# Transposing the attention probabilities and the middle activations on VectorE in 32x32 squares

**Profile.** One profiled execution on the slowest core, in us unless ns is written; L12 is line 12 of the kernel. 1 busy time (PEld: TensorE's weight loads), 2 busy tenths in 40 slices (PEclk: granted clock), 3 DMA queues, 4 the chain that ended last, 5 costly groups with the idle time before them and its releaser, 6 DMA issues.

```text
span 262.0 us, 5245 instructions; the slowest of 8 cores (260.2 to 262.0 us)
## 1 busy us (share of the span) xinstructions
PE 257.3 (98%) x2112; PEld 249.9 (95%) x2112; DVE 158.9 (61%) x410; ACT 81.4 (31%) x143; POOL 6.6 (3%) x22
## 2 busy tenths in 40 slices
PE   8989999999999999999999999999999999999995
PEld 8979999999999999999999999999999999999994
DVE  1550287755946451412123278888888888888784
ACT  2373215542511712111111373134133223403400
POOL 0000000000300000000002200000000000000000
PEclk9999999999999999999999999999999999999999
DMA  5999999999999989799999997999999999991002
GB/s 148 310 309 361 312 344 343 259 308 334 341 341 335 294 296 278 261 240 274 351 337 346 328 331 247 348 318 328 334 345 332 354 321 318 314 365 57 3 0 80
DMA packets 18647, 74.97 MB, mean 286 GB/s; under 512 B 1472, under 2 KB 1984, under 8 KB 18624
## 3 DMA queue, kind: packets, MB, share of 16 engines
q1 hardware_dynamic: 18624, 74.64, 86.5%
HBM read 74.11 MB, written 0.52 MB: 285 GB/s over the span
## 4 chain that ended last, share of the span: by engine, by line
PE 92%; DMA 5%; SPq 2%; issue 0%; DVE 0%
PE psum L837 71%; PE psum L1013 12%; PE psum L901 5%; DMA ring<-in_w_u 5%; SPq L366 1%; PE psum L884 1%; PE psum L849 1%; PE psum L956 0%; PE psum L968 0%; PE psum L934 0%; PE psum L914 0%; PE psum L1002 0%; SPq L373 0%; PE psum L919 0%; DVE scratch L821 0%
## 5 line engine op out<-in xcount | busy, mean ns | idle before, releaser
L837 PEld LDWEIGHTS psum<-scratch,ring 128*128 128x128 f32 x704 | 81.7, 190 | 1.6
L837 PE MATMUL psum<-scratch,ring 128*128 128x130 f32 x704 | 82.0, 274 | 0.0
L837 PE MATMUL psum<-h,ring 128*128 128x130 f32 (+1 forms) x640 | 76.7, 276 | 1.1 <-DMA ring<-in_w_u 1.1
L837 PEld LDWEIGHTS psum<-h,ring 128*128 128x128 f32 x640 | 73.8, 191 | 1.7 <-DMA ring<-in_w_u 1.5
L438 ACT ACTIVATE scratch<-psum,const_sb 128x130 f32<-128x130 f32 (+1 forms) x25 | 9.3, 374 | 51.8 <-PE psum L837 51.8
L564 DVE TENSOR_TENSOR split_lo<-ring,split_hi 128x2048 fp32r<-128x2048 f32 x11 | 25.1, 2284 | 0.0
L541 ACT ACTIVATE parts_hi<-scratch 128x128 fp32r<-128x128 f32 x22 | 6.8, 310 | 51.4 <-DVE scratch L810 51.4
L751 DVE TENSOR_TENSOR scratch<-psum,scratch 128x130 f32<-128x130 f32 x16 | 4.7, 293 | 29.6 <-PE psum L837 29.1
L432 ACT ACTIVATE split_hi<-ring 128x2048 fp32r<-128x2048 f32 x11 | 20.9, 1897 | 0.0
L1013 PE MATMUL psum<-split_hi,parts_hi 128*128 128x512 f32 (+1 forms) x46 | 19.3, 421 | 0.0
L1013 PE MATMUL psum<-split_lo,parts_hi 128*128 128x512 f32 (+1 forms) x46 | 17.8, 387 | 0.0
(11 more groups left out here) (142 smaller groups left out, 285.7 us busy)
## 6 DMA issues: line engine op xcount, KB each, us to landing
ring<-in_w_up SPq DMA_DIRECT2D x22, 1024.0 KB, 9.8
ring<-in_w_down SPq DMA_DIRECT2D x11, 1024.0 KB, 10.7
ring<-in_w_ga SPq DMA_DIRECT2D x8, 768.0 KB, 20.8
ring<-in_w_gc SPq DMA_DIRECT2D x8, 768.0 KB, 7.6
ring<-in_w_gb SPq DMA_DIRECT2D x8, 768.0 KB, 5.9
ring<-in_w_a SPq DMA_DIRECT2D x5, 1024.0 KB, 21.6
ring<-in_w_out SPq DMA_DIRECT2D x4, 1024.0 KB, 8.8
ring<-in_w_kq SPq DMA_DIRECT2D x5, 512.0 KB, 8.8
```

The lines of the kernel that those rows point to most:

```text
L837: mm = pe.matmul(bank(z % 4, width), ring[:, n % RING, at + k * P:at + (k + 1) * P], moving[:, k, first:first + width], start=k == 0, stop ...
```

**Starting point.**

- profiled execution: 263.93 us, span 262.0 us on its slowest core
- span of the cores: 260.2 to 262.0 us
- TensorE (PE): 257.3 us busy, 98%
- VectorE (DVE): 158.9 us busy, 61%
- ScalarE (ACT): 81.4 us busy, 31%
- GpSimd (POOL): 6.6 us busy, 3%
- chain that ended last: PE 92%, DMA 5%, SP queue 2%
- granted TensorE clock: 1.0 on all cores

**Reference program.**

```python
def hybrid_layer(x, ...):                      # x: (1, 1024, 1024) float32
    h = rmsnorm(x, mix_norm_g)
    z = h @ w_in + b_in
    a_b, a_c, a_h, q, k, v, s_u, s_v, gate = jnp.split(z, SPLIT_POINTS, axis=-1)
    y_a = a_b * causal_dwconv(a_c * a_h, conv_a_w)
    y_b = sliding_window_attention(q, k, v, q_norm_g, k_norm_g, attn_sink)
    y_c = spatial_gating(gelu(s_u), gelu(s_v), sgu_norm_g, sgu_w, sgu_b)
    proj = einsum('bsnc,ncd->bsnd', stack([y_a, y_b, y_c], axis=2), w_branch)
    merged = sum(sigmoid(gate) * proj, axis=2)
    x = x + merged @ w_out                     # the middle activations, x1 in the kernel
    hf = rmsnorm(x, ffn_norm_g)
    up = causal_dwconv(hf @ w_up, conv_f_w)    # width 3, 2 * 2816 columns
    g, val = jnp.split(up, 2, axis=-1)
    return x + (silu(g) * val) @ w_down
# attention: p = softmax with a sink over a band of 128 keys; o = p @ v
```

**Patch.** ScalarE's two copies and TensorE's two groups of transposes go, and so does the identity matrix that they used. VectorE transposes 32x32 squares from SBUF to SBUF instead. For the probabilities, each of the first four blocks of branch c is followed by four transposes of 32 partitions by 256 elements (and, in the first of them, four more of 32 by 64); the attention product comes after block 5 of branch c instead of after block 4, and the copy of its result after block 6 instead of after block 5. For x1, the first half of the features is turned behind the blocks 4 to 7 of the output projection, and the second half in the steps 1, 3, 5 and 7 of the up stage, each time in four transposes of 32 partitions by 128 elements.

```diff
                 sigmoid(Z_GC, i, KD)
-                if i == 3:
-                    act.wait_ge(probs_turned, 1)
-                    act.activation(probs_t, banks(4, TILES * P), ACT.Copy).then_inc(probs_t_ready, 1)
             for i in range(KD):
                 sigmoid(Z_GB, i, 2 * KD)
...
             act.wait_ge(x1_summed, 1)
             act.activation(rms_x1[:, :], bank(4, W), ACT.Sqrt, bias=eps[:, :], scale=1.0 / D).then_inc(x1_rooted, 1)
-            act.wait_ge(x1_turned, 1)
-            act.activation(x1_rows[:, :], banks(6, D), ACT.Copy).then_inc(x1_rows_ready, 1)
-
             split_down(0)
...
+            turned = probs_t.rearrange("p (a b) -> p a b", b=P)
+
+            def turn_probs(step):
+
+                dve.wait_ge(probs_ready, 1)
+                rows = slice(step * SQUARE, (step + 1) * SQUARE)
+                for quadrant in range(P // SQUARE):
+                    keys = slice(quadrant * SQUARE, (quadrant + 1) * SQUARE)
+                    dve.transpose(turned[keys, 0:8, rows], tiles[rows, 0:8, keys]).then_inc(probs_t_ready, 1)
+                    if step == 0:
+                        dve.transpose(turned[keys, 8:TILES, rows], tiles[rows, 8:TILES, keys]).then_inc(probs_t_ready, 1)
+
             def attention_out():
...
                 merge(Z_GC, i, KD)
-                if i == 5:
+                if i < P // SQUARE:
+                    turn_probs(i)
+                if i == 6:
                     attention_out()
             for i in range(KD):
                 merge(Z_GB, i, 2 * KD)
...
+            def turn_x1(half, step):
+
+                first = half * KD // 2
+                dve.wait_ge(*read_of(Z_OUT + first + KD // 2 - 1))
+                for quadrant in range(P // SQUARE):
+                    feats, tokens = (slice(n * SQUARE, (n + 1) * SQUARE) for n in (quadrant, step))
+                    rows = x1_rows[tokens, first * P:(first + KD // 2) * P].rearrange("p (k f) -> p k f", k=KD // 2)
+                    dve.transpose(rows[:, :, feats], x1[feats, first:first + KD // 2, HALO + step * SQUARE:HALO + (step + 1) * SQUARE]
+                                  ).then_inc(x1_rows_ready, 1)
...
                 dve.tensor_scalar(x1_g[:, i, :], x1[:, i, :], col(C_FFN + i), None, ALU.mult).then_inc(x1_gained, 1)
+                if i >= KD // 2:
+                    turn_x1(0, i - KD // 2)
...
                 if r % 2 == 0:
                     split_down(r // 2)
+                elif r < 8:
+                    turn_x1(1, r // 2)
                 dve.wait_ge(conv_done, 2 * r + 2)
...
-            dve.wait_ge(x1_rows_ready, 1)
+            dve.wait_ge(x1_rows_ready, 2 * (P // SQUARE) ** 2)
...
-            def turn_probs():
-                pe.wait_ge(probs_ready, 1)
-                pe.wait_ge(ident_in, 16)
-                for t in range(TILES):
-                    cols = slice(t * P, (t + 1) * P)
-                    mm = pe.transpose(banks(4, TILES * P)[:, cols], probs[:, cols], ident)
-                mm.then_inc(probs_turned, 1)
-
             def attend():
 
-                pe.wait_ge(probs_t_ready, 1)
+                pe.wait_ge(probs_t_ready, (P // SQUARE) ** 2 + P // SQUARE)
                 pe.wait_ge(v_ready, 2)
...
                 product(Z_GC + 2 * i + 1, y_c, tiles=KB, ready=lambda k: (y_c_ready, k + 1))
-                if i == 2:
-                    turn_probs()
-                if i == 4:
+                if i == 5:
                     attend()
...
                 product(Z_OUT + i, merged, ready=lambda k: (merge_add, KD + k + 1))
-            for i in range(KD):
-                pe.wait_ge(*read_of(Z_OUT + i))
-                mm = pe.transpose(banks(6, D)[:, i * P:(i + 1) * P], x1[:, i, HALO:W], ident)
-            mm.then_inc(x1_turned, 1)
...
             last = range(FF_TILES - 2, FF_TILES)
-            pe.wait_ge(x1_rows_ready, 1)
```

More of the change, by code:

```diff
@@ L40 @@
 TILES = 10
+SQUARE = 32
 BLOCK = KD * P
@@ L54 @@
 C_CONVF = C_HEADS + P
-C_IDENT = C_CONVF + 2 * FF_TILES * 3
-N_CONST = C_IDENT + P
+N_CONST = C_CONVF + 2 * FF_TILES * 3
 Z_Q, Z_U, Z_A, Z_K, Z_GA, Z_GC, Z_GB, Z_OUT, Z_UP = 0, 4, 8, 20, 21, 37, 53, 69, 77
@@ L218, in bias @@
             return col(C_BIAS + BIAS_OF[z0] + i)
-        ident = const_sb[:, C_IDENT:C_IDENT + P]
         head_ones = const_sb[:, C_HEADS:C_HEADS + P]
@@ L230, in hybrid_layer @@
         xp_in = sem("xp_in")
-        ident_in = sem("ident_in")
+        conv_in = sem("conv_in")
         out_done = sem("out_done")
@@ L276, in hybrid_layer @@
         probs_ready = sem("probs_ready")
-        probs_turned = sem("probs_turned")
         probs_t_ready = sem("probs_t_ready")
@@ L286, in hybrid_layer @@
         x1_gained = sem("x1_gained")
-        x1_turned = sem("x1_turned")
         x1_rows_ready = sem("x1_rows_ready")
@@ L380, in _ @@
                     sp.dma_start(sgu_wt_sb[:, :, :], sgu_wt).then_inc(sgu_wt_in, 16)
-                    sp.dma_start(const_sb[:, C_CONVF:N_CONST], const[:, C_CONVF:N_CONST]).then_inc(ident_in, 16)
+                    sp.dma_start(const_sb[:, C_CONVF:N_CONST], const[:, C_CONVF:N_CONST]).then_inc(conv_in, 16)
                 if STREAM[n] == ("ga", 1):
@@ L790, in _ @@
             stepped(dve.tensor_scalar(rs_x1[:, 0:HALO], rs_x1[:, 0:HALO], col(C_MASK), None, ALU.mult))
-            dve.wait_ge(ident_in, 16)
+            dve.wait_ge(conv_in, 16)
             for r in range(FF_TILES):
@@ L1135 @@
             conv_a, np.tile(a["q_norm_g"][0], 2)[:, None], np.tile(a["k_norm_g"][0], 2)[:, None],
-            a["sgu_norm_g"][0].reshape(SG, P).T, sink, np.full((P, 1), float(core > 0), f), heads_of, conv_f, np.eye(P, dtype=f),
+            a["sgu_norm_g"][0].reshape(SG, P).T, sink, np.full((P, 1), float(core > 0), f), heads_of, conv_f,
         ], axis=1)
```

**After the run.** Change in run time: +0.98%.

The change makes the kernel slower: 266.89 us median (263.78 us before, same session), ratio 1.0098 with a 95% interval of 1.0076 to 1.012. A second set of runs on another chip gave 266.86 us against 264.12 us, ratio 1.0095 (1.0073 to 1.0118). One execution of the first set took 290.41 us with a lowered clock on two cores; it is not in the ratio.

The account below looks back on a forecast made before the run. The prediction took TensorE to bound the kernel, busy 257.3 of 262.0 us. Against 1.97 us saved, a stall gives back about 1.4 to 2.0 us, net between -0.6 and 0: 263.5 us, range 262.3 to 265.6 us.

Parts of the forecast that it names:

- TensorE loses 1.97 us of transposes; if nothing else moved, that much would be saved: On the chain that ended last, eighteen transposes leave TensorE: 1.09 us for the probabilities and 0.88 us for x1.
- The turn of the probabilities costs nothing in VectorE's waits, and the attention product can come a block later: Between merges, about 7 us of small transposes fit VectorE's 29.6 us idle; the later attention product stays ahead of its user.
- Half of the x1 turn also fits into the waits of the output projection: In the output projection, VectorE's waits were to take half of the x1 transposes; no separate size was given.
- A transpose of 32x128 starts 0.21 to 0.25 us after the one before, so sixteen are 3.4 to 4.0 us: In the up stage, sixteen VectorE transposes for the other half of x1 were priced at 3.4 to 4.0 us.
- About 0.5 us of the sixteen hides in the gap between the last tap of the convolution and the product of the gates: In the up stage, about 0.5 us of the transposes was to hide under the drain before the product of the gates.
- About 1.3 us is absorbed by VectorE's idle time: In the up stage, idle time was to absorb some 1.3 us, leaving 1.6 to 2.2 us VectorE delay at the last tile.
- A slack of at most 0.24 us at the last tile, then TensorE stalls: At the end, act_lo was ready at most 0.24 us before TensorE used it; the stall gives back about 1.4 to 2.0 us.
- At 0.35 us a transpose the time would be 265.4 us: Strongest way to the other side: up-stage transposes at 0.35 us cost 5.6 us, last tile 3.8 us late, about 265.4 us.

**Why the prediction was wrong.**

The main cause of the loss is VectorE in the up stage. It was already full there: its chain of 22 steps took 103.61 us, in which it stood idle ahead of the 44 new products for 1.2 us in all. The change put sixteen transposes of 32x128 into that chain, which became 107.2 us long on every core and set the end. With those sixteen left out the kernel took 262.36 us against 264.09 us before; with them it took 266.89 us against 263.78 us.

Point by point:

- **TensorE loses 1.97 us of transposes; if nothing else moved, that much would be saved.** The two groups were 1.09 and 0.88 us on the chain that ended last. The probabilities' 1.09 us was gained in full: from the first merge of branch c to the first x1 addition the kernel needed 41.15 us instead of 42.24, and with the probabilities' part alone the mean span of a core fell from 261.26 to 260.13 us. Of the 0.88 us of x1 only 0.50 arrived.
- **The turn of the probabilities costs nothing in VectorE's waits, and the attention product can come a block later.** Right. Sixteen transposes of 435 ns and four of 193 ns are 7.7 us, put where the merges still waited 20.6 us in sum.
- **Half of the x1 turn also fits into the waits of the output projection.** Wrong, by a small sum. A block took TensorE 1.79 us, while two operations and four transposes took VectorE 1.98 us. The last x1 addition came 0.44 us later after the first one (12.98 us, was 12.54). Behind the last addition the square root of the norm waited 0.95 us for a sum from TensorE before the change; after it, it follows ScalarE's table load of 1.28 us directly, so that this path was 0.94 us shorter. Of the 0.88 us saved on TensorE, 0.50 us were left when the up stage began.
- **A transpose of 32x128 starts 0.21 to 0.25 us after the one before, so sixteen are 3.4 to 4.0 us.** This step failed, and it is the largest part of what turned a forecast small gain into a loss. The pitch was taken from full-width operations on the same partitions. The transposes took 0.302 us each and did not overlap: four of them held VectorE for 1.31 to 1.35 us, or 0.33 us each, some 5.3 us in all.
- **About 0.5 us of the sixteen hides in the gap between the last tap of the convolution and the product of the gates.** Hardly. The start of the product behind the last tap was 0.39 us after that tap's start, and 1.58, 1.71, 1.73 and 1.73 us in the four steps with a turn. That is 5.2 us added, so some 0.1 us was hidden.
- **About 1.3 us is absorbed by VectorE's idle time.** About right: 5.2 us went in and the chain grew by 3.59 us, so 1.6 us was absorbed.
- **A slack of at most 0.24 us at the last tile, then TensorE stalls.** The stall was right: TensorE waited 1.87 us for the last act_lo. The slack gave nothing back: from the last act_lo to the end the kernel took 2.98 us before, and 2.97 to 2.99 us after on the cores that kept their clock. Two stalls in the middle of the stage, 0.4 us of idle time each, came with it; they are part of the same chain and not a further loss, since moving the transposes to the last steps left the chain at 107.20 us.
- **At 0.35 us a transpose the time would be 265.4 us.** This was named as the way to the other side, and it is what happened, with 0.33 us. With 0.33 us the same sum gives 5.3 - 0.5 - 1.3 = 3.5 us of delay, close to the 3.59 us measured, as two errors in it nearly cancel (0.1 us hidden in place of 0.5, 1.6 us absorbed in place of 1.3). Less the slack and the 1.97 us it ends at +1.3 us, or 265.1 us. Beyond it lay 0.38 us of x1 that did not arrive, the 0.24 us of slack that was none, and the clock.
- **The clock was no term of the sum.** TensorE did nothing in its wait at the end, and on part of the cores its granted clock fell from 1.0 to 0.5 (2.4 to 1.2 GHz) for the last products; on core 2 it fell 0.9 us after TensorE had resumed. A product of 256 columns then came every 0.21 us instead of every 0.12, and the time from the last act_lo to the end 3.6 to 4.3 us instead of 2.98. With the transposes in the last eight steps the wait was 3.5 us and the clock fell on nearly all cores: 268.13 us, against 264.09 us before on the same chip. With small products in the wait, the same kernel kept its clock and took 266.15 us, beside 266.86 us of the full change on the same chip. Over the executions behind the ratios the mean clock of a core was lowered (0.994 or less) in 1 of 176 cases with the kernel before, in 51 of 96 with the full change, in 27 of 32 with the transposes in the last steps, and in none of 80 where the wait was filled.

In sum: -1.09 (probabilities) - 0.50 (x1 off TensorE, net of the later additions) + 3.59 (VectorE in the up stage) = +2.00 us, which agrees with the kernel with transposes in the last steps and filled wait (266.15 against 264.12 us). The rest of the full change, 0.7 us on that chip (266.86 - 266.15), goes with the clock in part at least. That it is the clock alone is argued, not shown: the two kernels also differ in where the transposes stand, the intervals of their ratios overlap (1.0073 to 1.0118 and 1.0047 to 1.009), and eight extra products in the full change's own wait kept the clock at 1.0 without a visible gain in the median (ratio 1.0095 with and without them). By the mean span of a core the lowered clock costs 0.3 to 0.4 us: 263.65 and 263.69 us in the two sets of the full change, 263.36 and 263.25 us in the two kernels with a filled wait.

Why the transposes do not overlap can be read from their order. In the first turn of the probabilities, large ones (L726) and small ones (L728) alternate. A small one has the start partitions of the large one before it, for its input and for its output; the next large one writes to other partitions. The timeline of core 2:

```profile
93.78 0.42 DVE L726 STREAM_TRANSPOSE scratch<-probs 32x256 f32<-32x256 f32 x1
94.14 0.19 DVE L728 STREAM_TRANSPOSE scratch<-probs 32x64 f32<-32x64 f32 x1
94.36 0.43 DVE L726 STREAM_TRANSPOSE scratch<-probs 32x256 f32<-32x256 f32 x1
94.73 0.19 DVE L728 STREAM_TRANSPOSE scratch<-probs 32x64 f32<-32x64 f32 x1
...
96.80 1.83 DVE L726 STREAM_TRANSPOSE scratch<-probs 32x256 f32<-32x256 f32 x4
```

A small one behind a large one on the same partitions starts 0.06 us before the large one ends (0.36 us from start to start, for a length of 0.42 us). The next large one starts 0.03 us after the end of the small one. Where every transpose changes its output partitions, four take 1.83 us: about 0.465 us from start to start, for 0.435 us of work. The transposes of x1 change their input partitions each time, and pay 0.33 us for 0.30 us of work. The Trainium skill has a rule for this in its page "VectorE: DVE Perf Modes", section "Two Vector instructions with no wait between them": an instruction is held until every earlier Vector instruction has finished when one of its inputs starts in another quadrant (group of 32 partitions) than the first input of the instruction before it, or its output in another than the output before it. By that rule all sixteen transposes of the up stage are held, but for the first in the step that turns quadrant 0 onto quadrant 0, and the trace agrees: in that step it started 0.27 us after the tap before it (L621, 0.35 us long), in the next such step 0.38 us after, as these lines of core 2 show:

```profile
159.01 0.35 DVE L621 SCALAR_TENSOR_TENSOR scratch<-scratch,const_sb 128x128 f32<-128x128 f32 x1
159.28 1.29 DVE L793 STREAM_TRANSPOSE scratch<-x 32x128 f32<-32x128 f32 x4
...
169.47 0.35 DVE L621 SCALAR_TENSOR_TENSOR scratch<-scratch,const_sb 128x128 f32<-128x128 f32 x1
169.85 1.30 DVE L793 STREAM_TRANSPOSE scratch<-x 32x128 f32<-32x128 f32 x4
```

No run changed the partitions alone, so the rule rests on these timelines.

From 128 to 256 elements a transpose grows by 435 - 302 = 133 ns, 1.04 ns for each element more. The Trainium skill's "Vector Engine (DVE) Microarchitecture Reference", section "3.8 The reshape front-end and per-opcode configuration", says of the transpose: "Pipelined to sustain one element per cycle per lane." A steady rate between these two lengths agrees with that, but the 64-element ones, at 193 ns, are 42 ns shorter than the same rate would make them, so it does not give every length. What makes the turn dear here is its shape: an instruction works on 32 partitions of 128, so that each tile of 128x128 takes four of them, each with a part of its length that does not grow with the elements (302 - 133 = 169 ns by the two longer forms) and nearly all without overlap.

**What to carry to other kernels.**

An engine at 61% over a span can be full in the stage where the work is put: look at its idle time ahead of its first operation on each new product (1.2 us over 44 here), and count every added microsecond beyond that against the end. Price an operation on a few partitions by its own start-to-start time with the partitions it really changes between, not by that of a full-width neighbour. And when a wait is moved onto TensorE near the end, look at the granted clock behind it: the wait may cost more than its length.

**What the runs showed of the hardware that had not been expected.**

- VectorE operations that change their start partitions did not overlap: 0.33 us from start to start for 0.302 us of work, against 0.21 us for 0.29 us of work on the same partitions. By these numbers each lost 0.11 us, the sixteen an estimated 1.8 us.
- After an idle wait of 1.8 to 1.9 us, which all eight cores had, TensorE's granted clock went down to half on three of them in a profiled run of the full change; after one of 3.4 to 3.5 us, on seven of eight. The two windows below follow the wait on two cores of the full change, at nearly the same time:

```profile
core 2: us, PE busy (x) PEld busy (x) DVE busy (x) ACT busy (x) POOL busy (x), PEclk, DMA share, GB/s
...
259.20:262.20 3.00, 2.56 (x13) 2.27 (x11) 1.51 (x3) 0.00 (x0) 0.00 (x0) 0.51 0.34 125
```

```profile
core 4: us, PE busy (x) PEld busy (x) DVE busy (x) ACT busy (x) POOL busy (x), PEclk, DMA share, GB/s
...
259.20:262.20 3.00, 1.20 (x10) 0.99 (x9) 1.36 (x3) 0.00 (x0) 0.00 (x0) 1.00 0.49 174
```

- With small products of 130 columns in the wait the clock stayed at 1.0 (0.998 at least) on all cores, in both kernels where they were added.
